# Weight stream of an encoder layer: single pieces from piece 58 on, each issued when the piece three ahead has landed

## What was changed

The pairs end with pieces 56 and 57. Pieces 58 to 66 come as single pieces, each with its slot's semaphore; 67 to 69 are still cut into two, two and four parts. Before it issues a piece p from 58 to 69, SyncE waits until the DMA that brings piece p - 3 has added all its counts. The weights' order in HBM follows `RUNS`.

```diff
-GROUP, SINGLES = 2, 2
-RUNS = [(p, 1) for p in range(SINGLES)]
-RUNS += [(p, GROUP) for p in range(SINGLES, WHOLE - GROUP + 1, GROUP)]
+GATED = PIECES - 12
+GROUP, PAIRED = 2, range(2, 58)
+RUNS = [(p, 1) for p in range(PAIRED[0])]
+RUNS += [(p, GROUP) for p in PAIRED[::GROUP]]
 RUNS += [(p, 1) for p in range(RUNS[-1][0] + GROUP, WHOLE)]
...
         def _(sp):
+            def landed(p):
+                at, count = ARRIVAL[p]
+                sp.wait_ge(slot_in[at], count)
+
             def load_run(first, n):
+                if first >= GATED:
+                    landed(first - 3)
                 if first + n > SLOTS:
                     sp.wait_ge(piece_used, first + n - SLOTS)
...
             for p in PARTS:
+                landed(p - 3)
                 sp.wait_ge(piece_used, p - SLOTS + 1)
```

## The computation

```python
h = rms_norm(x, norm_mix_pre)
qa, ka, va, qx, pin, gl = split(h @ w_in)
merged = g0 * (window_attention(qa, ka, va) @ w_branch_a) \
       + g1 * (memory_attention(qx, mk, mv) @ w_branch_x) \
       + g2 * (multiscale_pool(pin) @ w_branch_p)
x = x + rms_norm(merged @ w_out, norm_mix_post)
h = rms_norm(x, norm_ffn_pre)
f = (silu(h @ w_ffn_gate) * (h @ w_ffn_up)) @ w_ffn_down
x = x + rms_norm(f, norm_ffn_post)
```

## Where the time went without the edit

| | before |
|---|---|
| time, median of 2 runs | 243.04 us (242.52 to 243.56) |
| the profiled execution's own time | 243.36 us |
| its span, slowest core (6) | 241.6 us |
| spans of the 8 cores | 239.4 to 241.6 us |
| TensorE busy, share of the span | 201.3 us, 83% |
| HBM read | 75.39 MB, 313 GB/s over the span |
| queue q1, which carries the weights | 93.8% of the 16 DMA engines' span |
| idle of TensorE before the `z<-slots,hT` matmuls | 13.4 us, 13.1 of it for `slots<-in_weights` |

### Its profile

One profiled execution on the slowest core, in us unless ns is written; L12 is line 12 of the kernel. 1 busy time (PEld: TensorE's weight loads), 2 busy tenths in 40 slices (PEclk: granted clock), 3 DMA queues, 4 the chain that ended last, 5 costly groups with the idle time before them and its releaser, 6 DMA issues.

```text
span 241.6 us, 2789 instructions; the slowest of 8 cores (239.4 to 241.6 us)
## 1 busy us (share of the span) xinstructions
PE 201.3 (83%) x1225; PEld 111.6 (46%) x1225; DVE 28.0 (12%) x60; ACT 31.6 (13%) x78; POOL 8.1 (3%) x24
## 2 busy tenths in 40 slices
PE   1989999999999999967669599666498879776991
PEld 0478845886453453312112255334254535453661
DVE  0310161104201200001230300000000000000002
ACT  4302300003312230000000203111011101100000
POOL 1100151000000000000000000000000000000000
PEclk9999999999999999997997979999578877887786
DMA  6999999999999999999999999999999999999811
GB/s 180 293 324 332 323 339 326 339 326 336 338 331 350 323 347 334 358 315 353 315 342 320 342 324 347 331 342 342 336 342 342 339 334 345 331 336 304 273 61 43
DMA packets 7358, 75.84 MB, mean 314 GB/s; under 512 B 1073, under 2 KB 1201, under 8 KB 2865
## 3 DMA queue, kind: packets, MB, share of 16 engines
q1 hardware_dynamic: 6832, 75.37, 93.8%
q10 hardware_dynamic: 514, 0.29, 0.4%
HBM read 75.39 MB, written 0.26 MB: 313 GB/s over the span
## 4 chain that ended last, share of the span: by engine, by line
issue 41%; DMA 29%; PE 25%; SPq 2%; DVE 1%; POOL 0%; ACT 0%; POOLq 0%; DVEq 0%
DMA slots<-in_weights 29%; PE z L522 10%; PE u L574 6%; PE s L583 6%; SPq L218 1%; PE u L695 1%; PE s L653 1%; DVE x_own L481 1%; PE t L565 1%; PE u L663 0%; PE s L672 0%; PE s L678 0%; PE s L689 0%; ACT late_square L281 0%; DVE hT L494 0%
## 5 line engine op out<-in xcount | busy, mean ns | idle before, releaser
L522 PE MATMUL z<-slots,hT 128*64 128x256 f32 x352 | 49.4, 444 | 13.4 <-DMA slots<-in_weights 13.1
L522 PEld LDWEIGHTS z<-slots,hT 128*64 128x64 f32 x352 | 28.1, 158 | 31.7 <-DMA slots<-in_weights 15.2
L522 PE MATMUL z<-slots,xT 128*64 128x512 f32 (+1 forms) x160 | 32.8, 554 | 0.2 <-DMA slots<-in_weights 0.2
L733 PE MATMUL s<-slots,fT 128*64 128x256 f32 x176 | 25.3, 455 | 4.6 <-DMA slots<-in_weights 4.6
L733 PEld LDWEIGHTS s<-slots,fT 128*64 128x64 f32 x176 | 16.4, 164 | 13.1 <-issue 5.4
L522 PEld LDWEIGHTS z<-slots,xT 128*64 128x64 f32 x160 | 10.8, 137 | 17.7 <-issue 15.5
L574 PE MATMUL u<-memT,slots 128*128 128x256 f32 x64 | 14.2, 381 | 0.0
L583 PE MATMUL s<-slots,memT 128*128 128x512 f32 x32 | 14.2, 595 | 0.0
L535 PE MATMUL z<-slots,xT 128*128 128x256 f32 x48 | 12.7, 431 | 0.8 <-DVE xT L373 0.8
L574 PEld LDWEIGHTS u<-memT,slots 128*128 128x128 f32 x64 | 12.0, 190 | 2.4 <-issue 0.8
L289 ACT ACTIVATE z_rows<-z,x_rstd 128x256 f32<-128x256 f32 x11 | 5.2, 474 | 59.5 <-PE z L522 53.3
(11 more groups left out here) (133 smaller groups left out, 110.5 us busy)
## 6 DMA issues: line engine op xcount, KB each, us to landing
slots<-in_weights SPq DMA_DIRECT2D x32, 2048.0 KB, 43.5
slots<-in_weights SPq DMA_DIRECT2D x3, 1024.0 KB, 12.0
slots<-in_weights SPq DMA_DIRECT2D x4, 512.0 KB, 42.7
mem_rows<-in_mem SPq DMA_DIRECT2D x1, 1024.0 KB, 20.9
slots<-in_weights SPq DMA_DIRECT2D x4, 256.0 KB, 26.4
x_rows<-in_x SPq DMA_DIRECT2D x1, 512.0 KB, 4.0
map_w<-in_w_map SPq DMA_DIRECT2D x1, 256.0 KB, 27.5
result<-x_own SPq DMA_DIRECT2D x1, 128.0 KB, 2.4
```

The lines of the kernel that those rows point to most:

```text
L522: ins = pe.matmul(dst[CHUNK * b:CHUNK * b + CHUNK, :], rows, w[:, at + size * b:at + size * b + size], start=first, stop=last)
L733: ins = pe.matmul(s[CHUNK * b:CHUNK * b + CHUNK, c, 0:256], fT[:, j, :], w[:, at + apart * b:at + apart * b + 256], start=(j == 0), stop=( ...
```

## Forecast, written ahead of the run

The prediction took TensorE to wait for weight pairs until 221.6 us, then to be bound by its own late-started block. Gains of 1.3 + 1.1 = 2.4 us gave 240.6 us, range 238.0 to 243.4.

## Measured

New time over old: 1.0135, so slower.

The changed kernel takes 247.72 us (median of 11 runs, 244.79 to 249.44) where the kernel before takes 243.66 us on the same chip (median of 10, 242.52 to 245.21). The ratio is 1.0135, with a 95% interval of 1.0093 to 1.0177: it is slower, by some 3.3 us. (The medians are over all runs and the ratio is over the fast ones alone, which leaves out the slowest runs, so the medians lie further apart than the ratio says.)

What follows compares the result with a forecast made beforehand.

Steps and rivals of the forecast that it cites:

- 1.3 us gained by single pieces: At the end of the stream, piece 64 starts alone about 3 us earlier; the end comes about 234.5 us instead of 235.8.
- 1.1 us by evening-out: From 228 to 234 us ever fewer engines move data; holding early engines back was to gain 1 to 1.5 us.
- the block of 14.12 us: TensorE's matmuls of pieces 64 to 69 from 221.66 us, run without waiting, 2.35 us a piece.
- Three pieces are 9.3 us of data against 2.4 to 4.0 us from issue to landing: At the gated issues, 2.4 us for a small transfer and 4.0 us for 512 KB; the queue should not run dry.
- If it does run dry, 0.6 us at each of twelve issues: Strongest rival: the late engine idles at each issue, 7 us added, 2.4 gained, 248 us; no chance of its own given.

## Afterwards

### Why the prediction was wrong

The prediction was 240.6 us, between 238.0 and 243.4, made of 1.3 us gained by single pieces and 1.1 us by evening-out. The kernel took 247.7 us beside 243.7 before, with a ratio of 1.0135 (1.0093 to 1.0177).

The main cause is that the first waits let the DMA engines run dry, and the wait at piece 59 alone is enough for the whole loss. There SyncE waits until the pair 56/57 has landed on the latest of the sixteen DMA engines, and only piece 58, 3.1 us of data, is queued behind the pair. In the kernel before, the first and the last engine finish this pair 5.0 to 7.9 us apart, so the earliest runs out 1.9 to 4.8 us before the signal. With this single wait left of the twelve, the kernel was 1.9% slower than before (1.4% to 2.5%); with all twelve, 1.35% (0.9% to 1.8%); with none, 0.2% faster (0.6% faster to 0.1% slower); with the nine waits from piece 61 on, which meet no pair, 0.3% slower (0.1% faster to 0.7% slower). In the changed kernel piece 58 waits for the pair 54/55 in the same way, with 6.2 us of data behind it; with single pieces from 56 on, which spares the wait at 59 its pair but not the one at 58, the loss was 0.6% (0.2% to 1.0%). How the loss of the changed kernel divides between the two waits is not shown.

Point by point:

- **"TensorE ends late because it started its last pairs late; single pieces take the block apart."** The mechanism is there: the block of 14.12 us became single pieces, each started as it landed, and the last matmuls ended 0.8 us after the last landing. The size was not reached. Single pieces without any wait for a landing ran at 0.9976 (0.9943 to 1.0009) of the time before, some 0.6 us where 1.3 us were forecast, and no gain at all is inside the interval.
- **"Holding the early engines back lets the late ones catch up, 1 to 1.5 us."** This did not come. The nine waits from piece 61 on did bring the engines together (2.1 to 3.6 us apart at piece 64, against 4.0 to 7.6 us without a wait), and the ratio was 1.0028 (0.9987 to 1.0069) beside 0.9976 without waits: no gain is seen, and idle time of the early engines was lost. With waits for the piece six ahead the ratio was 0.9999 (0.9969 to 1.0030), but there the engines stayed 4.2 to 8.0 us apart, so that is no test of this step. In the change the mean rate from 184 to 220 us fell from 335.5 to 299.3 GB/s, which is 36 x (1 - 299.3/335.5) = 3.9 us of stream, and the measured loss is 3.3 us (1.35% of 243.7). The fall of the share, 0.99 to 0.92, makes 2.5 us of it; the rest is that the busy engines bring less.
- **"Three pieces are 9.3 us of data against 2.4 to 4.0 us from issue to landing, so the queue should not run dry, even where 59 waits for the whole pair with only 58 behind it."** This is the step that failed. It compared the data in flight with the time from issue to landing and left out how far the engines are apart. The wait ends with the latest engine, and the queue that matters is that of each single engine. In the kernel with the one wait, core 2's engines finished the pair over 6.9 us, with 3.1 us of data behind it: when the pair had landed, 10 of 16 had delivered piece 58 too, and from 196 to 197 us the share was 0.23. Then the new piece needed 2.2 us to its first data. After the hole the engines were level (0.5 to 1.3 us apart at piece 59 in the changed kernel), and the later waits cost little.
- **"If it does run dry, 0.6 us at each of twelve issues."** The direction was right and the form wrong. It was one hole of about 3.8 us of engine time on the slowest core, not twelve small ones: with only 58, 59 and 60 waiting the loss was the same, 1.5% (0.7% to 2.3%). That the 248 us of this rival lie near the measured 247.7 us is luck.

On the 2.2 us: they are core 2's. In the kernel with the one wait, the time from the start of the issue until the DMA share rose to one was 0.75 to 1.0 us on cores 0, 3, 5 and 7 and 2.25 to 2.5 us on cores 1, 2, 4 and 6. The Trainium skill's page "DMA: Bandwidth & Descriptors", section "Latency and other measured facts", gives about 0.6 us to the first byte for a DMA issued from SyncE. The four quick cores come near that figure and the four others do not; the measurement decides. In the changed kernel, too, one core of each pair of neighbours was late at this point (6.0 to 6.4 us from the pair's landing to piece 59's first, against 4.3 to 4.5 us), and these four are its slowest, with spans of 243.8 to 245.5 us beside 240.0 to 242.0 us. The same page's section "Rules for kernel authors" has the rule to issue a DMA early and wait for its semaphore late, so that its fixed cost is overlapped; the change issues the last pieces late instead. The runs agree with the rule where too little is queued behind the wait (1.9% lost by one wait with 3.1 us of data behind it), and show no measurable cost where a lot is (0.9999 with the waits six pieces ahead).

What stays open: why the engines bring only 243 to 289 GB/s for 9 us after the hole, although all are busy. It is not the size of the pieces, since single pieces without waits ran at 333 to 363 GB/s in the same stretch. It is not a short queue either: with the wait at 59 alone, core 2 had eight pieces issued by 202.1 us and still brought 276 and 281 GB/s from 203 to 209 us. Divided by its share, the mean rate from 184 to 220 us is 336 to 339 GB/s in the three kernels whose engines stay apart (before, no wait, six ahead) and 325 to 330 GB/s in the five in which they come together. That fits the thought that level engines carry less, but it is not shown. That all cores start again together may play a part as well; neither was tried.

### What to carry to other kernels

Before you tie an issue to a landing, count what is queued behind the landing that is waited for, on the engine that is furthest ahead. The landing is that of the latest of sixteen, and a pair with one semaphore lands as late as its second half. If the amount behind the signal is not more than the distance between the engines plus the time from issue to data, the stream thins out or stops, and in a kernel bound by its stream that time does not come back. Here the distance was 5.0 to 7.9 us and the time to data up to 2.5 us. With 3.1 us of data behind the signal the loss beside the kernel before was 1.9%, with 6.2 us it was 0.3% to 0.6%, and with 12.4 us or more none was measured. A wait that looks harmless on the average in flight is to be judged at its first use, where the deep queue meets the shallow one.

### What the runs showed of the hardware

- The sixteen engines, which share each load of one queue, run apart by about two pieces of 1 MB: in the kernel before, the first and the last of the 16 counts of the pair 56/57 are 5.0 to 7.9 us apart on the eight cores. In the kernel with one wait, 10 of core 2's engines had also delivered the following piece when the pair was seen as landed.
- From the issue of a 1 MB load on a nearly empty queue to its data, in the kernel with one wait: 0.75 to 1.0 us on one core of each pair of neighbours (core 3: 193.75 to 194.5 us) and 2.25 to 2.5 us on the other (core 2: 196.28 to about 198.5 us). The quick one is the one that issued first.
- After an empty stretch the rate was lower at full busy share: 243 to 289 GB/s against 339 to 360 GB/s on core 2, for some 9 us. In the mean of the eight cores it was 249 GB/s from 202 to 205 us, against 334 GB/s before; from 199 to 202 us the cores that had restarted first (1, 3, 4 and 7) had brought 314 to 401 GB/s.
- In the changed kernel the engines stayed together once the gate ran: 0.6 to 2.4 us apart at piece 64, against 4.0 to 7.6 us without a wait. The waits from piece 61 on alone left them 2.1 to 3.6 us apart and cost 0.3% (-0.1% to 0.7%) beside the kernel before.
